# Near-token values computed behind the scores in a hybrid decoder layer

## The diff under test

The slot of the values of the nearest tokens (`v`) and its product move from behind the convolution's inputs to just behind the scores. Everything that the kernel derives from the list (slot numbers, fill positions, `AFTER_WINDOW`, which buffer each slot takes, the order of transfers) follows from it. `AFTER_WINDOW` is the last of the steps of kind `ws`, `v` and `score`; those are all that read `xn`.

```diff
     near_values = [("v", ATT_T + 2 * AJ)]
...
-    slots += mine(ATT_T) + [("pair", ATT_T + CJ)] + near_keys + [("absorb", 0), ("absorb", 1), ("score", 0), ("score", 1)]
+    slots += mine(ATT_T) + [("pair", ATT_T + CJ)] + near_keys + [("absorb", 0), ("absorb", 1), ("score", 0), ("score", 1)] + near_values
     slots += tail(0) + [("turn", 0)] + tail(CONV_T + CJ) + [("turn", 1)] + tail(CONV_T + 2 * CJ) + [("px", 0), ("px", 1)] + mine(CONV_T)
-    slots += near_values + [("pv_far", 0), ("pv_far", 1), ("pv_near",)]
+    slots += [("pv_far", 0), ("pv_far", 1), ("pv_near",)]
     slots += gate(2) + branch(2) + gate(1) + gate(0) + branch(1)
```

## The computation

```python
h = rmsnorm(x, norm_mix_pre)
p_rwkv, p_conv, p_attn, p_gate = jnp.split(h @ w_in, IN_SPLITS, axis=-1)
y_a = rwkv7_time_mix(p_rwkv, ...)        # a recurrence over all 512 tokens, 8 heads of 64
y_b = short_conv_mix(p_conv, conv_w)     # B * conv3(C * xc)
y_c = dilated_attention_mix(p_attn)      # 3 groups of 4 heads, dilation 1, 4, 16
g_a, g_b, g_c = jnp.split(jax.nn.sigmoid(p_gate), 3, axis=-1)
merged = g_a * (y_a @ wb_a) + g_b * (y_b @ wb_b) + g_c * (y_c @ wb_c)
x = x + rmsnorm(merged @ w_out, norm_mix_post)
h = rmsnorm(x, norm_ffn_pre)
gate, up = jnp.split(h @ w_ffn_in, 2, axis=-1)
x = x + rmsnorm((jax.nn.silu(gate) * up) @ w_ffn_out, norm_ffn_post)
```

## Where the time went without the edit

| what | value |
|---|---|
| time, median of 3 runs | 380.83 us (379.42 to 382.99) |
| profiled execution, its own time | 377.68 us |
| span of its slowest core (all: 366.1 to 376.1) | 376.1 us |
| TensorE matmul busy | 317.4 us (84%) |
| VectorE busy | 144.3 us (38%) |
| ScalarE busy | 117.8 us (31%) |
| HBM read over the span | 86.62 MB, 231 GB/s |

### One profiled run, no edit

One profiled execution on the slowest core, in us unless ns is written; L12 is line 12 of the kernel. 1 busy time (PEld: TensorE's weight loads), 2 busy tenths in 40 slices (PEclk: granted clock), 3 DMA queues, 4 the chain that ended last, 5 costly groups with the idle time before them and its releaser, 6 DMA issues.

```text
span 376.1 us, 8900 instructions; the slowest of 8 cores (366.1 to 376.1 us)
## 1 busy us (share of the span) xinstructions
PE 317.4 (84%) x3663; PEld 186.5 (50%) x3663; DVE 144.3 (38%) x334; ACT 117.8 (31%) x248; POOL 3.7 (1%) x11
## 2 busy tenths in 40 slices
PE   0989899998998789779799887887979799999673
PEld 0434344446877668668698565533425233332131
DVE  1627465364564246650146750763171200000001
ACT  2313786867313331113621132011341310000002
POOL 1000000000100000000000000000000000000000
PEclk9999999999998999887959998999998989999999
DMA  7999930233496230673915359999999999999991
GB/s 133 344 315 342 318 125 10 102 109 118 124 309 215 113 113 3 222 230 113 291 47 180 159 177 308 318 339 341 340 346 345 343 331 313 325 339 340 342 379 38
DMA packets 13591, 87.45 MB, mean 232 GB/s; under 512 B 1648, under 2 KB 1904, under 8 KB 3696
## 3 DMA queue, kind: packets, MB, share of 16 engines
q1 hardware_dynamic: 13104, 85.31, 67.9%
q0 software_dynamic: 448, 1.57, 1.4%
HBM read 86.62 MB, written 0.26 MB: 231 GB/s over the span
## 4 chain that ended last, share of the span: by engine, by line
PE 52%; DVE 15%; DMA 11%; issue 9%; SPq 7%; ACT 6%; DVEq 1%; ACTq 0%
PE ps L1321 16%; DMA w_raw_att<-weights 9%; PE ps L1339 8%; SPq L620 6%; PE ps L1332 4%; PE ps L1539 3%; PE ps L1516 3%; DVE tt L1182 3%; PE ps L1393 2%; PE ps L1368 2%; DMA w_raw<-weights 2%; DVE wt L1174 2%; PE ps L1506 1%; DVE qb L1158 1%; DVE wt L1153 1%
## 5 line engine op out<-in xcount | busy, mean ns | idle before, releaser
L1321 PE MATMUL ps<-xn,w_raw 128*128 128x512 f32 x112 | 49.3, 595 | 1.8 <-DVE xn L979 1.8
L1321 PEld LDWEIGHTS ps<-xn,w_raw 128*128 128x128 f32 x112 | 21.0, 190 | 29.5 <-issue 29.5
L1105 DVE SCALAR_TENSOR_TENSOR f_tok<-ps,small,f_silu 128x256 f32<-128x256 f32 (+1 forms) x6 | 2.8, 462 | 60.5 <-ACT f_silu L794 60.5
L1321 PE MATMUL ps<-xg,w_raw 128*128 128x512 f32 x32 | 16.2, 659 | 9.3 <-DMA w_raw<-weights 9.3
L1332 PE MATMUL ps<-xs_own,w_raw 128*64 128x68 f32 (+1 forms) x576 | 22.6, 240 | 1.8 <-ACT rw L673 1.4
L1332 PEld LDWEIGHTS ps<-xs_own,w_raw 128*64 128x64 f32 x576 | 20.7, 152 | 3.9 <-issue 3.5
L1339 PE MATMUL ps<-w_raw,h_t 128*64 128x512 f32 x80 | 19.9, 636 | 2.3 <-DMA w_raw<-weights 2.2
L1182 DVE TENSOR_TENSOR tt<-tt,ps 64x128 f32<-64x128 f32 (+1 forms) x48 | 13.8, 287 | 19.5 <-PE ps L1539 19.0
L1539 PE MATMUL ps<-qb,wt 64*64 64x32 f32 x512 | 12.0, 225 | 9.5 <-issue 4.9
L1539 PEld LDWEIGHTS ps<-qb,wt 64*64 64x64 f32 x512 | 10.3, 138 | 15.9 <-issue 15.8
L1144 DVE TENSOR_TENSOR mt<-ps,consts 128x256 f32<-128x256 f32 x16 | 6.2, 420 | 27.2 <-PE ps L1516 17.3
(11 more groups left out here) (264 smaller groups left out, 527.8 us busy)
## 6 DMA issues: line engine op xcount, KB each, us to landing
w_raw<-weights SPq DMA_DIRECT2D x42, 1024.0 KB, 16.9
w_raw_rwkv<-weights SPq DMA_DIRECT2D x12, 1024.0 KB, 19.3
w_raw_xn<-weights SPq DMA_DIRECT2D x6, 1024.0 KB, 18.2
w_raw_att<-weights SPq DMA_DIRECT2D x5, 1024.0 KB, 22.0
w_raw_mix<-weights SPq DMA_DIRECT2D x4, 1024.0 KB, 15.4
x_win<-x_window SPq DMA_DIRECT2D x4, 512.0 KB, 9.4
w_raw<-x_tok SPq DMA_DIRECT2D x2, 1024.0 KB, 11.7
w_raw_score<-weights SPq DMA_DIRECT2D x2, 1024.0 KB, 21.8
```

Source lines behind the costliest of these rows:

```text
L1321: ins = t_.matmul(ps[:, bank(u), 0:many], w[:, c:c + P], given, start=(k == 0), stop=(k == KT - 1))
```

## Forecast, written ahead of the run

Bound by the weight stream from about 219 us; 2.1 MB leaving its saturated part saves about 6.2 us, less 1 to 2 us idle DMA, leaving 4 to 5 us of 380.83: 376.0 us, between 372.5 and 380.0.

## Timing with the edit

Run time went down by 0.65%.

| | before | after |
|---|---|---|
| time, median of 20 runs | 379.61 us | 378.56 us |
| ratio after to before, 95% interval | | 0.9935 (0.9906 to 0.9964) |
| profiled execution, its own time | 377.68 us | 377.11 us |
| spans of its eight cores | 366.1 to 376.1 us, mean 371.0 | 367.6 to 375.6 us, mean 370.7 |

The change makes the kernel faster by 0.65%, about 2.5 us (0.0065 x 379.61).

The account below looks back on a forecast made before the run.

Parts of the forecast that it names:

- faster: Outcome for the whole kernel's time, predicted at 376.0 us from 380.83; given chance 0.60.
- the same: Outcome in which the whole kernel's time counts as unchanged; given chance 0.32.
- The kernel is bound by the weight stream from about 219 us on, and buffers opened earlier shorten it: From 219 us to the end, DMA is 0.84 to 1.00 busy; megabytes in SBUF before saturation decide the time.
- 2.1 MB or 6.2 us, less 1 to 2 us of idle DMA ahead of 231 us, leaves 4 to 5 us: Two 1.05 MB transfers over xn leave the saturated stream, 6.2 us at 340 GB/s; idle DMA takes some back.
- The change adds and removes no work: Near values and neighbours only swap places in the fill between the recurrence's steps; only a buffer release moves.
- not where TensorE's matmuls stand: Megabytes in SBUF before the stream saturates count; the position of TensorE's matmuls does not; no size given.
- keep their place: Later openings, attention's three buffers at 231.27 us, do not move, as the summed cost ahead is the same.
- Slower through the convolution's late inputs, 385 us: Convolution too late for the VectorE step reading it; recurrence slips by more than the stream gains; slower had chance 0.08.

## Looking back

### Why the prediction was right in its direction and wrong in what it left out

The change moves the product of the near tokens' values forward in TensorE's list, and with it the release of two weight buffers. It made the kernel 0.65% faster (ratio 0.9935, 0.9906 to 0.9964), 2.5 us; 4.8 us were forecast (380.83 to 376.0). The time after, 378.56 us, is within the forecast range of 372.5 to 380.0, but the case that was given the largest chance, faster (0.60), did not come: 0.65% counts as the same.

**The main cause is two effects of opposite sign.** The early release is worth 4.2 us, and the new order of TensorE's work costs 1.8 us. The run that kept the new order but held the release back to its old place took 1.0047 (1.0021 to 1.0074) of the time before. Dividing, the release alone is 0.9935 / 1.0047 = 0.989, or 4.2 us of 380, good to some 1.5 us by the two intervals. A second experiment agrees, without an interval: with the order left as it was and only the release made early (the product read other tokens) the kernel took 371.8 us beside 376.3 in the runs that the ratios keep (two of 8, and 20 of 23 before), and 373.4 beside 376.4 as medians of all runs, so 4.5 or 3.0 us less.

**The kernel is bound by the weight stream from about 219 us on, and buffers opened earlier shorten it: right.** With the release held back no gain was left. From 231 us on the DMA engines' share is 1.00 in both kernels. The change had moved 34.7 MB by 190 us and 40.5 MB by 219 us, the same order with the release held back 33.0 and 38.9 MB (means of eight cores), so the release put 1.6 MB ahead of the saturated part. The larger DMA share from 190 to 219 us after the change (0.59, before 0.41) is not this lead: with the release held back it is 0.59 too, as the new order had moved 1.8 MB less than the old by 190 us and only 0.2 MB less by 219 us.

**2.1 MB or 6.2 us, less 1 to 2 us of idle DMA ahead of 231 us, leaves 4 to 5 us: the result holds for the release alone, partly by luck.** It measured 4.2 us. From 219 to 225 us the DMA share, mean of eight cores, is 0.78 after and 0.97 before, which is 1.2 us (0.20 x 6). But that holds the delay by the new order as well: with only the release made early the share is 0.88, or 0.5 us. So the idle time was put too high for the release, and that run was 1.9 MB ahead at 250 us, some 5.6 us at 340 GB/s, of which 3.0 to 4.5 us came out; where the rest went stays open. With the change itself the lead was 1.4 MB at 219 us and 0.8 MB at 250 us.

**"The change adds and removes no work", so that only the megabytes count, "not where TensorE's matmuls stand": the step that failed.** No instruction was added, but the new order by itself cost 1.8 us. In the trace with the release held back tiles 1 and 2 of the recurrence (two of its four tiles of 128 tokens) take 86.5 us in place of 85.1, and the stalls of TensorE without any wait in them 8.5 us in place of 7.0; with the change they take 87.4 us, with 10.0 us of stalls. The step that said the later openings "keep their place" failed with it: attention's three buffers opened at 225.6 us with the order alone and at 226.5 us with the change, in place of 224.7 us, in the very stretch in which the DMA share fell to 0.78 with the change. The summed cost ahead of a step fixes the order of work, not its hour.

**Slower through the convolution's late inputs, 385 us: did not happen.** Between 140 and 235 us all of VectorE's waits, on every core, are for TensorE; it never waits for the copies of those inputs. The slowest core after:

```profile
DVE state L1202 <- PE ps L1571: 19.3, 4, 11.2
DVE mt L1144 <- PE ps L1516: 8.4, 3, 4.1
DVE tt L1182 <- PE ps L1539: 8.0, 8, 2.3
```

(engine and line, what it waited for, us in total, times, longest). And a run with the near values between the two blocks of convolution inputs, which leaves the last of these inputs as late, was faster than before (0.9953).

**What is not settled.** That the order costs time is shown; that it does so by the stalls is only borne out by the traces, in which tile length follows them about one to one, and in which TensorE never waits for weights in the two tiles. What the stalls wait for the traces do show: 263 of the 264 in these tiles (six kernels, all cores) end 0.8 to 1.7 us behind the end of a packet of the instruction queue, where 15% of moments picked at random lie, so as far as the traces can tell TensorE stood waiting for instructions. The early transfers lengthen the tile that they run beside, by 2.6 us in the new order and 1.5 us in the old (tile 1), but the next tile gives 1.8 and 1.1 us back; what is left, 0.8 and 0.4 us, is within the spread of the cores. Released at the start of tile 2 instead, they left tile 1 at 42.6 us, and tile 2 took 45.0 us, with no gain clear of noise (0.9979, 0.9940 to 1.0017). The near values between the convolution's inputs broke up the long run of narrow products and took 0.9% less than the order of the change, but its single trace has only 0.3 us less stall than the run with the new order and the release held back. No run took the stalls themselves away.

### What to carry to other kernels

When a list of work also decides when buffers come free, a move in it is two changes: price the release and the order apart, and test each by holding the other still. A release is worth its bytes at the stream's rate only as far as the stream stays busy until the next openings, so price a delay of the work that opens these as well. A sum that counts only what is moved and what is computed misses how the instructions arrive: look whether an idle time without a wait ends behind a packet of the instruction queue, and leave room in the range when wide and narrow products change places.

### What the runs showed of the hardware that was not expected

TensorE stops without a wait at the same few instructions on several cores, for lengths that vary: ahead of the last product of line 1485 in tile 1 after the change, 1.60 us on core 0 and 4.44 us on core 2. The page shows instruction traffic on a queue of its own, 30 packets with 0.49 MB, about 16 KB each. On core 2 such a packet started at 172.17 us and took 0.96 us; TensorE, still since 170.05 us, went on at 174.49 us, 1.36 us behind its end. So it is with nearly all of these stalls, as told above. They stand 121 to 127 products apart, or a multiple of that, at the same places on the cores of a kernel, and 13 or 14 packets fall into the two tiles. Between two such places the faster the products are worked off, the more often a stall ends the stretch: 61 of 69 stretches that took under 4 us, 1 of 26 that took 8 us or more. That would make the order matter, since it decides where the wide and slow products lie; no run changed this alone. The Trainium skill (Runtime: NRT & Kernel Launch, "Instruction fetch mechanics") says that engines refill their instruction memory in blocks of 16 KiB, and that crossing a block's edge is "mostly hidden". The packet size agrees; here, with 7 to 10 us of such stalls in two tiles, the crossings are not hidden, and the measurement decides.

The slowest core after the change lost time behind its stream as well. Its last two groups of products took 2.77 and 3.69 us where 1.94 and 1.95 us are usual, as the granted clock (the column before the DMA share) fell from full speed to 0.51, close to the lower of its two levels; the engine had stood still for 2.07 us, waiting for weights, right before:

```profile
358.00:363.00 5.00, 1.94 (x8) 0.57 (x8) 0.35 (x1) 0.00 (x0) 0.00 (x0) 1.00 0.70 290
363.00:367.00 4.00, 3.41 (x11) 1.05 (x13) 0.00 (x0) 0.63 (x2) 0.00 (x0) 0.63 0.03 12
367.00:371.00 4.00, 3.44 (x8) 0.59 (x6) 0.00 (x0) 1.58 (x3) 0.00 (x0) 0.51 0.00 0
```

Three of the eight cores after and one before had at least one such slow group at the end, in one execution each; on the slowest core it cost 2.6 us (2.77 + 3.69 less 1.94 + 1.95), as much as the change gained.
